# One of four weight sums made by an accumulating DMA in a two-layer decoder trunk

## The chip, the cores and the metric

The kernel runs on one core of a Trainium2 chip. The metric is device time in microseconds (us) of one execution. Of three timed runs of the kernel before, the median is 1965.33 us, the lowest 1965.3, the highest 1966.58. A profiled execution of the same program was recorded by the hardware profiler; all rows below are from it.

## What is computed

A trunk of two layers over 256 tokens of width 2048, in float32. Layer 0 mixes tokens by pooling and by a gated unit, layer 1 by a convolution; behind each stands a dense feed-forward block, and the change touches only these two blocks:

```python
def swiglu_ffn(x, norm_pre, w_gate, w_up, w_down, norm_post):
    h = rms_norm(x, norm_pre)
    a = jax.nn.silu(jnp.einsum('bsd,df->bsf', h, w_gate)) * jnp.einsum('bsd,df->bsf', h, w_up)
    y = jnp.einsum('bsf,fd->bsd', a, w_down)
    return x + rms_norm(y, norm_post)
```

The hidden width is 5632. Every float32 factor is cut into a high and a low part (`hi`, `lo`), and a product is made of three matrix products on TensorE: hi by hi, hi by lo, lo by hi.

## The kernel before

**Units and quads.** All weights lie in memory as units of 128 x 1024 float32 (512 KB), four units (s = 0 to 3) to a quad q. Four buffers (slots) hold them: `raw[:, s]` as loaded, `w_hi[:, s]` and `w_lo[:, s]` as split. A unit passes along this chain: SyncE (SP) loads it into `raw` (L459) and waits before that until the low part of the same slot of the quad before has been made; ScalarE (ACT) copies it into `w_hi` (L667), once TensorE is done with the same slot of the quad before (`units_used`); VectorE (DVE) makes `w_lo = raw - w_hi` (L1083, or L1085 with a gain); TensorE multiplies. Each slot of `raw` is one buffer deep, so the next load of a slot starts only when VectorE has finished with it.

**The feed-forward block.** Gate and up weights come in 11 chunks of four quads (42.16 us of the trace per chunk in the middle), the down weights in two halves (j = 0 and 1) of 11 quads each.

**Seven-product pairs.** In some quads the first two units are taken as a 2 x 2 block matrix, b11 and b12 the halves of `raw[:, 0]`, b21 and b22 those of `raw[:, 1]`, and multiplied in seven products in place of eight, by Strassen's scheme in Winograd's form (`fast_pair`, L1874 to 1880 of TensorE). In every layer these are quads 1 and 2 of the gate chunks 1 to 9 (18 pairs), quads 4 to 9 of the first half of the down weights and quads 2 to 9 of the second (6 and 8 pairs in a row): 32 pairs in a layer, 64 in all. Plain quads stand before each of the runs.

**The four weight sums.** For each pair `sum_units` makes on VectorE, each 128 x 512:

```python
after(nc.vector.tensor_tensor(t3, b12, b22, ALU.add))                              # L1330
nc.vector.tensor_tensor(b12, b11, b12, ALU.add).then_inc(raw_corner_ready, 1)      # L1331
after(nc.vector.tensor_tensor(t2, t3, b11, ALU.add))                               # L1332
nc.vector.tensor_tensor(t4, t2, b21, ALU.add).then_inc(raw_sum_ready, 1)           # L1333
```

`after` makes VectorE wait for its own result. The second sum overwrites b12 in `raw[:, 0]`, so ScalarE waits for it (`raw_corner_ready`) before it splits slot 0. The other three go to `raw_sum`, are split by L846 (ScalarE, `sum_hi`) and L1338 (VectorE, `sum_lo`), and are used by TensorE behind the products of slots 0 and 1.

**Order.** The order on every engine is written out by hand. On VectorE, in a run of down pairs it is: sums of quad q, split of slots 0 and 1, `lo_sums`, split of slots 2 and 3, sums of quad q + 1. In a gate chunk other work stands between: `close` (L1362), `hidden` (L1309), the transposes (L1314), `add_parts` (L1353 to 1356). GpSimd (POOL) issues a few DMAs (`load_post`, L565), makes small roots (L558) and, in the convolution alone, splits weights (L573); in the feed-forward blocks it has one DMA to issue, between the gate and the down weights.

Of the kernel before, what the change touches and what calls it, by code (L numbers as in the profile page):

```python
# [25 lines left out]
ALU = mybir.AluOpType  # L26
# [17 lines left out]
UNIT = 1024  # L44
# [137 lines left out]
def trunk(nc, d_x, d_xT, d_consts, d_units, d_vecs, d_taps, d_ident, d_bs, d_lng, d_lnb, d_bpw2, d_post, d_hid, d_out):  # L182
    with ExitStack() as ctx:
# [175 lines left out]
        hT_hi_ready = sem("hT_hi_ready")  # L359
        hT_lo_ready = sem("hT_lo_ready")  # L360

        raw_corner_ready = sem("raw_corner_ready")
        raw_sum_ready = sem("raw_sum_ready")
        sum_hi_ready = sem("sum_hi_ready")
        sum_lo_ready = sem("sum_lo_ready")
# [189 lines left out]
        def _(pool):  # L555
# [4 lines left out]
            def load_post(e):  # L560
# [3 lines left out]
                    pool.wait_ge(sum_lo_ready, LAYER_SUMS * (e // 2) + GATE_SUMS)  # L564
                pool.dma_start(gpost[:], d_post[e:e + 1, :].to_broadcast([P, D])).then_inc(post_landed, 16)  # L565

            def norm_in(b):
                for t in range(T):
                    inv_root(x_var_ready, 2 * b + t + 1, x_rs[:, t:t + 1], x_var[:, t, 1:2], x_rs_ready)
# [41 lines left out]
            pool.wait_ge(rs_spread, 1)  # L611
            load_post(0)
            norm_out(0)
            load_post(1)
            norm_out(1)

            wait_y(pool, 1, 1, 1)
# [23 lines left out]
            nc.gpsimd.memset(bias_rows[:].bitcast(F32), 0.0).then_inc(bias_cleared, 1)  # L641
            inv_root(cvar_ready, 1, crs[:], cvar[:, :, 1], crs_ready)
            norm_out(2)
            load_post(3)
            norm_out(3)


# [1 line left out]
        def _(act):  # L649
# [170 lines left out]
            def ffn(layer, q0, gain, par, e):  # L820
# [16 lines left out]

                def split_fast(q, n, raw_sum):

                    act.wait_ge(raw_corner_ready, n)  # L840
                    split(q, 0)
                    split(q, 1)
                    act.wait_ge(raw_sum_ready, n)
                    if n > 1:
                        act.wait_ge(sums_used, n - 1)
                    nc.scalar.activation(sum_hi[:], raw_sum, ACT.Copy).then_inc(sum_hi_ready, 1)  # L846
                    split(q, 2)
                    split(q, 3)
# [205 lines left out]
        def _(dve):  # L1054
# [249 lines left out]
            def ffn(layer, q0, gain, par, e):  # L1304
# [17 lines left out]
                def sum_units(q, n, raw_sum):  # L1322

                    if n > 1:
                        dve.wait_ge(sum_lo_ready, n - 1)
                    for s in range(2):
                        dve.wait_ge(raw_landed[s], landings(q, s) * 16)
                    b11, b12, b21, b22 = [raw[:, s, h * BANK:(h + 1) * BANK] for s in range(2) for h in range(2)]
                    t3, t2, t4 = [raw_sum[:, n * BANK:(n + 1) * BANK] for n in range(3)]
                    after(nc.vector.tensor_tensor(t3, b12, b22, ALU.add))  # L1330
                    nc.vector.tensor_tensor(b12, b11, b12, ALU.add).then_inc(raw_corner_ready, 1)  # L1331
                    after(nc.vector.tensor_tensor(t2, t3, b11, ALU.add))  # L1332
                    nc.vector.tensor_tensor(t4, t2, b21, ALU.add).then_inc(raw_sum_ready, 1)  # L1333

                def lo_sums(n, raw_sum, sum_lo):
# [816 lines left out]
```

## Time and profile before

| | |
|---|---|
| median of 3 timed runs | 1965.33 us |
| profiled execution, its own time | 1966.42 us |
| its span, first to last instruction | 1964.7 us (1.7 us lie around it) |
| TensorE busy | 1948.4 us, 99% of the span |
| VectorE busy | 1572.6 us, 80% |
| ScalarE busy | 1113.2 us, 57% |
| GpSimd busy | 200.4 us, 10% |
| mean granted TensorE clock | 0.999 |
| bytes moved | 408.13 MB, mean 208 GB/s |
| share of 16 DMA engines: loads by SP | 61.4% |
| share of 16 DMA engines: DMAs by GpSimd | 1.3% |

Times in the rows are microseconds from the start of the span, unless a column says ns. A row of the timeline gives start, duration, engine, line, operation, what it writes and reads, and in brackets how long its engine stood idle before it and what ended that. "DMA to landing" is the time from the issue of a DMA to the moment its semaphore says that all data is there.

### The profile page before, as it was taken

What the parts mean: (1) busy time and instruction counts of PE and PEld (TensorE: products, weight loads), DVE (VectorE), ACT (ScalarE), POOL (GpSimd) and SP (SyncE); (2) the same over time, 40 slices, a digit from 0 to 9 for tenths busy, and PEclk for the clock granted to TensorE, in tenths of its full rate; (3) what the DMA queues carried; (4) which work ended last, traced back from release to release, by engine and by line L of the source; (5) the groups of instructions that cost most, each with busy time, mean ns of one, the idle gap of its engine ahead of it and who ended that gap; (6) DMA issues with size and microseconds to landing.
All of it is one profiled execution on the core that took longest, in us unless ns stands there. A gap on an engine that the chain in (4) does not pass through costs nothing.

```text
span 1964.7 us, 26395 instructions
## 1 busy us (share of the span) xinstructions
PE 1948.4 (99%) x9678; PEld 1656.5 (84%) x9678; DVE 1572.6 (80%) x2033; ACT 1113.2 (57%) x1395; POOL 200.4 (10%) x124
## 2 busy tenths in 40 slices
PE   9999999999999999999999999999999999999998
PEld 7898888888888888888999988788888888888886
DVE  5755478888888868788699996688888888688787
ACT  6544465555555545555688876465555555455453
POOL 1000000000000000000489950000000000000000
PEclk9999999999999999999999999999999999999999
DMA  9645556667766766656355545466666677766564
GB/s 334 231 146 189 179 174 233 214 230 225 232 228 220 241 226 208 206 190 215 125 193 179 186 140 194 162 196 242 227 223 213 220 228 241 242 203 214 190 215 152
DMA packets 138011, 408.13 MB, mean 208 GB/s; under 512 B 15330, under 2 KB 38498, under 8 KB 137378
## 3 DMA queue, kind: packets, MB, share of 16 engines
q1 hardware_dynamic: 135796, 396.84, 61.4%
q0 software_dynamic: 2096, 9.70, 1.3%
q8 instruction: 76, 1.25, 0.3%
q14 instruction: 43, 0.35, 0.1%
HBM read 392.84 MB, written 13.63 MB: 207 GB/s over the span
## 4 chain that ended last, share of the span: by engine, by line
PE 98%; DVE 1%; ACT 0%; DMA 0%; issue 0%; POOL 0%; SPq 0%; DVEq 0%; ACTq 0%; POOLq 0%
PE acc L1688 68%; PE acc L1880 5%; PE acc L1879 5%; PE acc L1878 5%; PE acc L1699 4%; PE acc L1701 4%; PE acc L1700 4%; DMA raw<-in_units 0%; PE acc L2040 0%; PE acc L1992 0%; PE acc L1740 0%; PE acc L1738 0%; PE acc L2018 0%; DVE x L1119 0%; DVE xT_lo L1129 0%
## 5 line engine op out<-in xcount | busy, mean ns | idle before, releaser
L667 ACT ACTIVATE w_hi<-raw 128x1024 fp32r<-128x1024 f32 x480 | 502.2, 1058 | 491.4 <-PE acc L1688 275.0
L1083 DVE TENSOR_TENSOR w_lo<-raw,w_hi 128x1024 fp32r<-128x1024 f32 x412 | 493.7, 1218 | 146.5 <-ACT w_hi L667 144.9
L1085 DVE SCALAR_TENSOR_TENSOR w_lo<-raw,vecs,w_hi 128x1024 fp32r<-128x1024 f32 x222 | 282.2, 1282 | 160.5 <-ACT w_hi L667 160.1
L667 ACT ACTIVATE w_hi<-raw,vecs 128x1024 fp32r<-128x1024 f32 x222 | 254.9, 1152 | 249.8 <-PE acc L1688 169.7
L1688 PE MATMUL acc<-w_hi,xT_hi 128*128 128x512 f32 x1240 | 383.4, 390 | 2.3 <-DVE w_lo L1085 1.8
L1688 PE MATMUL acc<-w_lo,xT_hi 128*128 128x512 f32 x1240 | 381.9, 389 | 0.0
L1688 PE MATMUL acc<-w_hi,xT_lo 128*128 128x512 f32 x1240 | 381.8, 389 | 0.0
L1688 PEld LDWEIGHTS acc<-w_hi,xT_hi 128*128 128x128 f32 x1240 | 231.7, 188 | 52.4 <-issue 3.5
L1688 PEld LDWEIGHTS acc<-w_lo,xT_hi 128*128 128x128 f32 x1240 | 232.8, 188 | 48.6
L1688 PEld LDWEIGHTS acc<-w_hi,xT_lo 128*128 128x128 f32 x1240 | 232.8, 188 | 48.5
L1699 PE MATMUL acc<-xT_hi,w_hi 128*128 128x256 f32 x640 | 181.2, 283 | 0.0
L1700 PE MATMUL acc<-xT_lo,w_hi 128*128 128x256 f32 x640 | 181.1, 283 | 0.0
L1701 PE MATMUL acc<-xT_hi,w_lo 128*128 128x256 f32 x640 | 181.1, 283 | 0.0
L573 POOL TENSOR_TENSOR w_lo<-raw,w_hi 128x1024 fp32r<-128x1024 f32 x68 | 162.7, 2415 | 17.7 <-ACT w_hi L667 17.7
L1688 PE MATMUL acc<-w_hi,hT_hi 128*128 128x512 f32 x480 | 148.6, 389 | 0.0
L1688 PE MATMUL acc<-w_hi,hT_lo 128*128 128x512 f32 x480 | 148.5, 389 | 0.0
L1688 PE MATMUL acc<-w_lo,hT_hi 128*128 128x512 f32 x480 | 148.4, 389 | 0.0
L1700 PEld LDWEIGHTS acc<-xT_lo,w_hi 128*128 128x128 f32 x640 | 122.9, 192 | 0.0
L1699 PEld LDWEIGHTS acc<-xT_hi,w_hi 128*128 128x128 f32 x640 | 122.9, 192 | 0.0
L1701 PEld LDWEIGHTS acc<-xT_hi,w_lo 128*128 128x128 f32 x640 | 122.9, 192 | 0.0
L1541 DVE SCALAR_TENSOR_TENSOR acc<-gated,taps,acc 128x256 f32<-128x256 f32 x270 | 114.7, 478 | 1.2 <-ACT acc L965 1.2
L1688 PEld LDWEIGHTS acc<-w_hi,hT_hi 128*128 128x128 f32 x480 | 89.9, 188 | 19.1 <-issue 0.5
(274 smaller groups left out, 2704.5 us busy)
## 6 DMA issues: line engine op xcount, KB each, us to landing
raw<-in_units SPq DMA_DIRECT2D x702, 512.0 KB, 4.2
hid_turned_blocks<-tok SPq DMA_DIRECT2D x44, 256.0 KB, 4.1
tok<-hid_turned_blocks SPq DMA_DIRECT2D x176, 64.0 KB, 2.1
gpost<-in_post POOLq DMA_DIRECT2D x4, 1024.0 KB, 8.4
x<-in_x POOLq DMA_DIRECT2D x4, 512.0 KB, 9.4
c_raw<-in_consts POOLq DMA_DIRECT2D x4, 512.0 KB, 7.3
out<-x SPq DMA_DIRECT2D x8, 256.0 KB, 2.8
xT_raw<-in_xT SPq DMA_DIRECT2D x3, 512.0 KB, 8.1
```

Of the source, the lines that this page charges most:

```text
L573: nc.gpsimd.tensor_tensor(w_lo[:, s, :], raw[:, s, :], w_hi[:, s, :], ALU.subtract).then_inc(lo_ready_pool, 1)
L667: nc.scalar.activation(w_hi[:, s, :], raw[:, s, :], ACT.Copy, scale=scale).then_inc(hi_ready, 1)
L1083: ins = nc.vector.tensor_tensor(w_lo[:, s, :], raw[:, s, :], w_hi[:, s, :], ALU.subtract)
L1085: ins = nc.vector.scalar_tensor_tensor(w_lo[:, s, :], raw[:, s, :], vecs[:, gain:gain + 1], w_hi[:, s, :], ALU.mult, ALU.subtract)
L1541: nc.vector.scalar_tensor_tensor(out, gated[:, n % RING, j:j + SEQ], taps[:, n, j:j + 1], m, ALU.mult, ALU.add).then_inc(tap_done, 1)
L1688: last = mm(acc[:, 4 * par + 2 * t + h, :], xs, ws[:, s, h * BANK:(h + 1) * BANK], start=start and ws is w_hi and xs is xh, stop=stop and ...
L1699: mm(out, wh, xT_hi[:, k, :], start=start and half == 0, stop=False, skip_group_check=True)
L1700: mm(out, wh, xT_lo[:, k, :], start=False, stop=False, skip_group_check=True)
L1701: return mm(out, wl, xT_hi[:, k, :], start=False, stop=stop, skip_group_check=True)
L1878: mm(acc[:, bank, :], a_hi, b_hi, start=start, stop=False, skip_group_check=resumed)
L1879: mm(acc[:, bank, :], a_hi, b_lo, start=False, stop=False, skip_group_check=resumed)
L1880: return mm(acc[:, bank, :], a_lo, b_hi, start=False, stop=stop, skip_group_check=resumed)
```

## The change

The sum b11 + b12 is no longer made by VectorE. GpSimd waits until `raw[:, 0]` has landed and issues a DMA that reads b11 again from memory (128 x 512, 256 KB) and adds it onto b12 in `raw[:, 0]` in place. ScalarE and VectorE wait for that DMA (`corner_landed`). VectorE makes the other three sums from it: t2 = (b11 + b12) + b22, then t3 = t2 - b11 and t4 = t2 + b21.

```diff
+            def add_corner(q, n):
+                pool.wait_ge(raw_landed[0], landings(q, 0) * 16)
+                pool.dma_start(raw[:, 0, BANK:UNIT], d_units[q * 4, :, 0:BANK], accum_op=ALU.add).then_inc(corner_landed, 16)
+
+            def ffn(layer, q0):
+                for i in FAST_CHUNKS:
+                    for c in FAST_QUADS:
+                        add_corner(q0 + 4 * i + c, gate_sum(layer, i, c))
+                load_post(2 * layer + 1)
+                for j in range(2):
+                    for c in FAST_DOWN[j]:
+                        add_corner(q0 + Q_FF + j * FFC + c, down_sum(layer, j, c))
...
-            load_post(1)
+            ffn(0, Q_F0)
             norm_out(1)
...
-            load_post(3)
+            ffn(1, Q_F1)
             norm_out(3)
...
                 def split_fast(q, n, raw_sum):
-                    act.wait_ge(raw_corner_ready, n)
+                    act.wait_ge(corner_landed, n * 16)
                     split(q, 0)
...
-                    after(nc.vector.tensor_tensor(t3, b12, b22, ALU.add))
-                    nc.vector.tensor_tensor(b12, b11, b12, ALU.add).then_inc(raw_corner_ready, 1)
-                    after(nc.vector.tensor_tensor(t2, t3, b11, ALU.add))
+                    dve.wait_ge(corner_landed, n * 16)
+                    after(nc.vector.tensor_tensor(t2, b12, b22, ALU.add))
+                    nc.vector.tensor_tensor(t3, t2, b11, ALU.subtract)
                     nc.vector.tensor_tensor(t4, t2, b21, ALU.add).then_inc(raw_sum_ready, 1)
```

On VectorE, in a run of down pairs, from the sums of one pair to those of the next, this stood before (`down_raw_sum` holds the three sums, `down_sum_lo` their low parts; in brackets the semaphores waited for):

```order
L1330 TENSOR_TENSOR down_raw_sum<-raw 128x512 [waits raw_landed1,raw_landed0,sum_lo_ready]
L1331 TENSOR_TENSOR raw<-raw 128x512 [waits dve_step]
L1332 TENSOR_TENSOR down_raw_sum<-down_raw_sum,raw 128x512
L1333 TENSOR_TENSOR down_raw_sum<-down_raw_sum,raw 128x512 [waits dve_step]
L1083 TENSOR_TENSOR w_lo<-raw,w_hi 128x1024 [waits hi_ready] x2
L1338 TENSOR_TENSOR down_sum_lo<-down_raw_sum,sum_hi 128x1536 [waits sum_hi_ready]
L1083 TENSOR_TENSOR w_lo<-raw,w_hi 128x1024 [waits hi_ready] x2
```

and now (line numbers are 15 higher from here on):

```order
L1346 TENSOR_TENSOR down_raw_sum<-raw 128x512 [waits raw_landed1,corner_landed,raw_landed0,sum_lo_ready]
L1347 TENSOR_TENSOR down_raw_sum<-down_raw_sum,raw 128x512 [waits dve_step]
L1348 TENSOR_TENSOR down_raw_sum<-down_raw_sum,raw 128x512
L1098 TENSOR_TENSOR w_lo<-raw,w_hi 128x1024 [waits hi_ready] x2
L1353 TENSOR_TENSOR down_sum_lo<-down_raw_sum,sum_hi 128x1536 [waits sum_hi_ready]
L1098 TENSOR_TENSOR w_lo<-raw,w_hi 128x1024 [waits hi_ready] x2
```

One operation has gone, one of two waits of VectorE for its own result has gone with it, and the first sum waits for a further DMA.

On GpSimd, around the first feed-forward block, this stood before, from the roots of the norm ahead of it to the roots behind it:

```order
L558 TENSOR_TENSOR y_rs<-y_var,pow_exp 128x1 [waits y_var_ready] x2
L558 TENSOR_TENSOR x_rs<-x_var,pow_exp 128x1 [waits x_var_ready] x2
L565 DMA gpost<-in_post 128x2048 [waits sum_lo_ready,y_gained]
L558 TENSOR_TENSOR y_rs<-y_var,pow_exp 128x1 [waits y_var_ready]
L558 TENSOR_TENSOR x_rs<-x_var,pow_exp 128x1 [waits x_var_ready]
```

and now:

```order
L558 TENSOR_TENSOR y_rs<-y_var,pow_exp 128x1 [waits y_var_ready] x2
L558 TENSOR_TENSOR x_rs<-x_var,pow_exp 128x1 [waits x_var_ready] x2
L570 DMA raw<-in_units 128x512 [waits raw_landed0] x18
L565 DMA gpost<-in_post 128x2048 [waits sum_lo_ready,y_gained]
L570 DMA raw<-in_units 128x512 [waits raw_landed0] x14
L558 TENSOR_TENSOR y_rs<-y_var,pow_exp 128x1 [waits y_var_ready]
L558 TENSOR_TENSOR x_rs<-x_var,pow_exp 128x1 [waits x_var_ready]
```

Eighteen accumulating DMAs stand ahead of the one that was there and fourteen behind it; the second block has the same.

## Rows read from the trace of the kernel before

**Rows 1.** The page, part 1: busy us (share of span) and instructions.

```profile
PE 1948.4 (99%) x9678; PEld 1656.5 (84%) x9678; DVE 1572.6 (80%) x2033; ACT 1113.2 (57%) x1395; POOL 200.4 (10%) x124
```

**Rows 2.** Waits of TensorE: who waited, for whom, us, times, longest.

```profile
PE acc L1688 <- DVE w_lo L1085: 1.8, 1, 1.8
```

**Rows 3.** Source view of L1331, the sum that goes.

```profile
L1331 DVE TENSOR_TENSOR raw<-raw x64: 691/692/694, 301.8 to 1928.4; 128x512 f32<-128x512 f32 x64
```

**Rows 4.** Timeline of VectorE, one pair of the first down run.

```profile
794.51 0.69 DVE L1330 TENSOR_TENSOR down_raw_sum<-raw 128x512 f32<-128x512 f32 x1
...
797.16 2.35 DVE L1083 TENSOR_TENSOR w_lo<-raw,w_hi 128x1024 fp32r<-128x1024 f32 x2
...
804.71 0.69 DVE L1330 TENSOR_TENSOR down_raw_sum<-raw 128x512 f32<-128x512 f32 x1
```

**Rows 5.** SyncE there: the issue of slot 0's next load, and its landing.

```profile
798.56 0.33 SPq L459 DMA_DIRECT2D raw<-in_units  x1
...
DMA to landing us min/median/max: 3.1/3.1/3.1
```

**Rows 6.** GpSimd's DMAs, source views of L608 (256 KB) and L565 (1 MB).

```profile
L608 POOL DMA_DIRECT2D bs<-in_bs x1: 617/617/617, 64.4 to 64.4; - x1
...
DMA to landing us min/median/max: 6.2/6.2/6.2
...
L565 POOL DMA_DIRECT2D gpost<-in_post x4: 538/582/595, 75.6 to 1663.6; - x4
...
DMA to landing us min/median/max: 6.2/8.4/9.5
```

**Rows 7.** Windows: stretch and us, busy us by engine, clock, DMA share, GB/s.

```profile
1663.00:1673.00 10.00, 10.00 (x46) 8.29 (x45) 8.43 (x10) 4.79 (x7) 0.59 (x1) 1.00 0.97 359
64.00:72.00 8.00, 8.00 (x37) 6.64 (x36) 7.89 (x9) 4.34 (x4) 2.66 (x5) 1.00 0.74 242
755.00:806.00 51.00, 51.00 (x227) 42.23 (x226) 45.81 (x48) 27.32 (x25) 0.00 (x0) 1.00 0.65 207
```

**Rows 8.** Timelines of VectorE and TensorE, first pair of both runs of layer 0.

```profile
757.72 2.35 DVE L1083 TENSOR_TENSOR w_lo<-raw,w_hi 128x1024 fp32r<-128x1024 f32 x2
...
761.41 0.39 PE L1878 MATMUL acc<-w_hi,hT_hi 128*128 128x512 f32 x1
...
851.93 2.35 DVE L1083 TENSOR_TENSOR w_lo<-raw,w_hi 128x1024 fp32r<-128x1024 f32 x2
...
855.25 0.39 PE L1878 MATMUL acc<-w_hi,hT_hi 128*128 128x512 f32 x1
```

**Rows 9.** Timeline of VectorE and TensorE, gate chunk 6 of layer 0.

```profile
499.02 1.28 DVE L1085 SCALAR_TENSOR_TENSOR w_lo<-raw,vecs,w_hi 128x1024 fp32r<-128x1024 f32 x1
...
512.24 2.35 DVE L1083 TENSOR_TENSOR w_lo<-raw,w_hi 128x1024 fp32r<-128x1024 f32 x2
...
523.61 2.35 DVE L1083 TENSOR_TENSOR w_lo<-raw,w_hi 128x1024 fp32r<-128x1024 f32 x2
525.88 1.75 DVE L1338 TENSOR_TENSOR gate_sum_lo<-gpost,sum_hi 128x1536 fp32r<-128x1536 f32 x1
...
526.81 0.39 PE L1878 MATMUL acc<-w_hi,xT_hi 128*128 128x512 f32 x1
...
541.18 1.28 DVE L1085 SCALAR_TENSOR_TENSOR w_lo<-raw,vecs,w_hi 128x1024 fp32r<-128x1024 f32 x1 [1.16 <-ACT w_hi L667]
```

**Rows 10.** Source view of L459 at 500.3, the load ahead of that pair.

```profile
DMA to landing us min/median/max: 4.5/4.5/4.5
```

**Rows 11.** Windows: that chunk, and its end behind the second pair.

```profile
508.38:550.54 42.16, 42.16 (x188) 34.91 (x187) 36.38 (x41) 23.12 (x23) 0.00 (x0) 1.00 0.69 226
524.80:542.46 17.66, 17.66 (x80) 14.62 (x79) 15.12 (x16) 10.41 (x11) 0.00 (x0) 1.00 0.76 248
```

**Rows 12.** Timeline of GpSimd: the fourth of four DMAs in a row.

```profile
32.86 0.54 POOL L596 DMA_DIRECT2D x<-in_x  x1 [6.98 <-issue]
```

More of the change, by code:

```diff
@@ L360, in trunk @@
         hT_lo_ready = sem("hT_lo_ready")
-        raw_corner_ready = sem("raw_corner_ready")
+        corner_landed = sem("corner_landed")
         raw_sum_ready = sem("raw_sum_ready")
```

## Prediction

> **What bounds the kernel now.** The page comes first: TensorE is busy 1948.4 of 1964.7 us, VectorE 1572.6 [rows 1]. Then TensorE's waits: the longest of them in the feed-forward products is one of 1.8 us [rows 2]; in the middle of the down weights TensorE is busy 51.00 of 51.00 us [rows 7]. So TensorE sets the time, and an operation taken off VectorE shortens nothing on the path. What can change the time is a weight part that comes later than TensorE wants it. The views to read for that are the timelines around a pair: when VectorE ends a low part, when TensorE starts on it, and what the next load of that slot waits for.
>
> **What goes.** 64 sums of 0.69 us [rows 3], 44 us of VectorE, and with each one of two waits for its own result. The four sums take 2.65 us up to the split behind them [rows 4], the three that stay about 2.0. On the path this is worth nothing, since TensorE doesn't wait there [rows 2]; it counts only as 0.65 us of slack gained per pair. A real gain would need TensorE to wait for VectorE somewhere in these blocks, and it doesn't.
>
> **What comes.** In each pair, between the landing of slot 0 and the first sum, stands a DMA that GpSimd issues, 64 in all. Call the time from its issue to its landing X. GpSimd itself is free: it has nothing else to do in these blocks but one load of gains, which it issues between the gate and the down pairs. Behind the new wait on VectorE stand the other sums, the splits of all four slots and, through them, SyncE's next loads and TensorE; behind that on ScalarE stand the high parts of the quad. The added bytes, 64 x 256 KB or 16.8 MB, go onto 408 MB, at a DMA share of 0.65 where the pairs stand [rows 7]; they are felt only as part of X.
>
> **The loop of slot 0 in a run of down pairs.** The slot is one buffer deep, so these steps follow one another: the low part of slot 0 ends (half of the 2.35 us behind 797.16, so at 798.4), SyncE issues the next load at 798.56, it lands 3.1 us later [rows 4, 5]; I take 0.2 and 3.2, since other loads of the run take a little more. Then GpSimd wakes and VectorE wakes behind it, 0.1 us each by estimate, half of what SyncE takes from the low part's end to its issue [rows 4, 5]; the DMA takes X, three sums take 2.0 and the next low part 1.2 [rows 4]. The loop is 0.2 + 3.2 + 0.1 + X + 0.1 + 2.0 + 1.2 = 6.8 + X. TensorE needs 10.20 us per pair, the distance of the two first sums at 794.51 and 804.71 [rows 4]. From X = 3.4 on the loop is longer than TensorE's work. Before, the sums followed the landing without X, and the loop was covered.
>
> How much of it TensorE sees: at the first pair of a run the low part of slot 0 ends at 757.72 + 1.2 = 758.9 and TensorE takes it up at 761.41, 2.5 us later; in the second run it is 853.1 and 855.25, 2.1 us [rows 8]. With the 0.65 us gained that is 3.1 and 2.8. I take the first pair of a run as on time, since a plain quad stands ahead of it. The run of six then costs 5 x (X - 3.4) - 3.1, the run of eight 7 x (X - 3.4) - 2.8, and two layers 24X - 93.4. It is zero up to about X = 3.9.
>
> **The gate chunks.** Here other work of VectorE stands between the pairs, and there is more room. In one chunk low part 0 of the quads ends at 500.3, 513.4, 524.8 and, a chunk on, 542.5; the chunk takes 42.16 us [rows 9, 11]. With the DMA, from the first to the second: 4.5 of load, issued as that low part ends [rows 9, 10], + 0.2 + X + 2.0 + 1.2 for two `close` + 1.2 = 9.1 + X, against 13.1. From the second to the third: 3.2 + 0.2 + X + 2.0 + 1.2 = 6.6 + X, against 11.4. For the rest VectorE has 15.1 us of work in 17.66 [rows 11]. The sum is 30.8 + 2X, and it reaches 42.16 at X = 5.7. A single delay is absorbed up to 1.9 us: the low sums end at 527.63 and are wanted at 526.81 + 12 x 0.225 = 529.5, with 0.225 us a product from 227 in 51.00 us [rows 7, 9].
>
> **The size of X.** No accumulating DMA is in the trace. The nearest row by size, shape and queue is the 256 KB load of L608: 6.2 us [rows 6], at a DMA share of 0.74 [rows 7], with two larger loads behind it on its own queue. The other bound comes from the fastest 1 MB load of L565, also 6.2 us [rows 6]: at 359 GB/s, the most that a window shows [rows 7], its bytes take 2.9 us, so 3.3 are fixed; a quarter of the bytes adds 0.7, and twice that, as the destination is read too, 1.5, which gives 4.8. The slowest row is 9.5 [rows 6], a megabyte beside a DMA share of 0.97. I take 5.8, nearer to the row of the same size than to the scaled one.
>
> The Trainium skill says otherwise: its page "DMA: Bandwidth & Descriptors", section "Anatomy of one DMA — SWDGE (gpsimd) path", fits such a DMA as 2.0 us plus the bytes at 436 GB/s, an estimate of 2.6 us here, and by it X would stay below 3.4 and the change would cost nothing. The trace does not agree where it can be compared: 6.2 against 2.6 for 256 KB, and 6.2 to 9.5 against 4.4 for 1 MB.
>
> **The sum at X = 5.8.** Down runs: 24 x 5.8 - 93.4 = 45.8 us. Gate: a chunk's loop is 42.4, 0.24 more than TensorE's 42.16; at the second pair the delay is (14.9 - 13.1) + (12.4 - 11.4) = 2.8 in the first such chunk, 0.9 beyond the slack, and eight more chunks add 8 x 0.24 = 1.9; so 2.8 a layer, 5.6 in all. Together 51 us onto the profiled execution's 1966.4 (its span and 1.7 around it), which is 1.1 us above the median; on the median of 1965.3 that is 2016 us, 2.6% slower. Where the stalls go: TensorE waits for low part 0 of nearly every down pair but the first ones, about 2.4 us at a time.
>
> At other sizes, by the same two sums: X = 4.8 gives 22 us and no loss in the gate, 1987; X = 6.2 gives 55 + 20 = 75, 2040; X = 7.4 gives 84 + 64 = 148, 2113.
>
> **Rivals.**
> First, it is not slower: the DMA lands within 3.9 us, the slot's loop stays under TensorE's 10.20 (and the 0.65 gained helps), and nothing on the path moves: 1965, within 0.2%. For it: 256 KB is a small part of what these engines move, and the 3.3 us taken as fixed come from a difference, not from a row. Against it: none of GpSimd's loads in rows 6 is under 6.2 us, and even the scaled one is 4.8. The Trainium skill's 2.6 us, cited above, would give this case.
>
> Second, it is much slower: the accumulation makes X 8 us and more. Adding in place has no row; each of 128 rows has to be read, added and written. Also, the fourth of four DMAs in a row stood 6.98 us on GpSimd with nothing to wait for in the program [rows 12], so the room for such DMAs is small, and one that needs more of it might go in two parts. At the slowest row, X = 9.5, the down runs give 24 x 9.5 - 93.4 = 135, and the gate a loop of 49.8, 7.6 a chunk, with the first delay some 69 a layer, 139 in all: 2239. Against it: at the pairs single DMAs stand 10 us and more apart, and 256 KB beside a share of 0.65 is not 1 MB beside 0.97.
>
> Third, the price of TensorE's pauses: the granted clock is 1.00 in all the windows [rows 7, 11], and in none does TensorE pause by 2.4 us in every 12.6. If the clock fell in the down runs, each per cent of the mean would be 20 us more. It goes with the second rival.
>
> Fourth, faster: it would have to come from traffic or VectorE's load slowing TensorE now, and TensorE's 51.00 of 51.00 [rows 7] leaves no place for it.
>
> **How the numbers follow.** The forecast, X between 4 and 7.4, has 0.71; not slower 0.12; much slower 0.14; faster 0.03. About 0.2% is what a measurement of this kernel can tell from no change. So faster by more than that 0.03, within it 0.12, slower 0.85. The range goes from X = 4.6 (17 us, 1982) to X = 7.4 (2113): below it are the not-slower and faster cases with 0.15 and a little of the forecast, above it a part of the second rival; with the forecast's own spread that leaves about 2 in 10 out.
>
> **What would show it.** In the profile of the changed kernel: the new DMAs' median from issue to landing is X, near 5.8, and the whole sum stands on it. The first sum of a pair is shown as waiting for that DMA, in nearly all down pairs. TensorE's waits for low parts come to some 50 us, most of them in the four down runs, at the products of slot 0, with pairs 12 to 13 us apart there; in gate chunks the period stays near 42.2 to 42.5. VectorE's busy time falls by 44 us, TensorE's stays at 1948. It is wrong if the DMA lands in under 4 us, if TensorE's waits stand elsewhere (at the sums' products or in the gate chunks), or if the loads of slot 0 themselves take clearly more than 3.2 us beside the new traffic: then the loop is longer than its X says.

## The result and the profile after

The changed kernel takes 2135.64 us (median of three, 2123.38 to 2143.4) against 1965.33: the ratio is 1.0851, with a 95% interval of 1.0829 to 1.0874. That is 8.5% slower, some 170 us, where 51 were forecast. The direction was right and the size was not: 2135.64 lies above the range's upper end of 2113. The profiled execution of the changed kernel took 2143.4 us, its span 2141.3; the span before was 1964.7, so the traces differ by 176.6 us.

The page of the changed kernel, part 1 (to be read against [rows 1]), and from part 4 the shares of the chain that ended last:

```profile
PE 2007.0 (94%) x9678; PEld 1677.6 (78%) x9678; DVE 1529.5 (71%) x1969; ACT 1110.8 (52%) x1395; POOL 256.0 (12%) x188
...
PE 48%; DMA 28%; DVE 17%; issue 3%; ACT 2%; SPq 2%; POOL 0%; DVEq 0%; ACTq 0%; POOLq 0%
```

VectorE is 43 us lighter, as foreseen (1572.6 before), and it was worth nothing. The chain of the kernel before was 98% TensorE; now half of it is not TensorE's: 28% is transfers, 17% VectorE. TensorE stands idle for 134.3 us (16.3 before), and is busy for 58.6 us longer with the same 9678 products, some of which ran at a lower granted clock. One such stretch, 3.4 us in the first run of six down pairs (stretch and us; busy us of TensorE, its weight loads, VectorE, ScalarE, GpSimd; clock, DMA share, GB/s):

```profile
861.60:865.00 3.40, 3.40 (x10) 2.62 (x9) 3.40 (x3) 0.65 (x1) 0.09 (x1) 0.50 0.84 270
```

TensorE's waits in the changed kernel (for whom: us, times, longest), the answer to [rows 2]:

```profile
PE acc L1893 <- DVE w_lo L1098: 106.0, 44, 5.1
PE acc L1703 <- DVE w_lo L1100: 12.8, 10, 3.6
```

The first row is TensorE at slot 0 of a pair. It has 44 waits, of which the 28 down pairs can be no more than 28: the gate waits too, against the forecast.

The new DMA, in the source view of its line, with its time from issue to landing, which the prediction called X:

```profile
L570 POOL DMA_DIRECT2D raw<-in_units x64: 845/865/917, 298.3 to 2100.4; - x64
...
DMA to landing us min/median/max: 3.6/6.6/7.9
```

X was taken at 5.8. Its median is 6.6, and it is no constant: 3.6 to 7.9.

**Where the time went.** The start of each pair's first product on TensorE, in this trace and in the one before, gives the delay that has come up by then. Its growth over each stretch, in us:

| kernel | gate, layer 0 | run of six | run of eight | gate, layer 1 | run of six | run of eight | ratio to before |
|---|---|---|---|---|---|---|---|
| changed | 45.5 | 17.8 | 27.5 | 34.9 | 17.6 | 26.4 | 1.0851 |

The four down runs cost 89.3 (forecast 45.8), the two gates 80.4 (forecast 5.6), the rest of the program 7. So two things are to be explained: a down run that is twice as dear, and a gate that was forecast nearly free.

The loop of a down pair can be read piece by piece. The chain of waits of the changed kernel in a down run of layer 0, one pair (start us, us, what it is):

```profile
959.81 4.58 DMA raw<-in_units
964.39 0.35 issue
964.74 7.43 DMA raw<-in_units
...
972.29 0.70 DVE down_raw_sum L1346
...
973.02 0.69 DVE down_raw_sum L1347
973.71 0.60 DVE down_raw_sum L1348
974.31 1.15 DVE w_lo L1098
...
975.63 3.31 DMA raw<-in_units
```

No piece of it is TensorE's. Slot 0's load takes 4.58 us, GpSimd starts the new DMA 0.35 later, X is 7.43, then come the three sums and the low part, and SyncE issues the next load: 15.82 us from load to load, where TensorE needs 10.20 [rows 4]. This is the loop that the prediction drew, with larger terms.

The same view in a gate chunk of layer 0, which held the surprise:

```profile
476.46 5.34 DMA raw<-in_units
481.79 0.35 issue
482.14 7.20 DMA raw<-in_units
...
493.74 1.22 DVE w_lo L1098
...
499.08 0.63 DVE tok L1329
...
499.73 5.72 DMA hid_turned_blocks<-tok
...
505.47 0.32 SPq L515
...
509.71 0.43 SPq L515
...
510.66 4.70 DMA raw<-in_units
...
515.38 1.16 ACT w_hi L682
...
520.50 3.59 DVE w_lo L1100 x3
...
524.11 5.39 DMA raw<-in_units
```

From the load of 476.46 to that of 524.11 a chunk takes 47.65 us, against 42.16 [rows 11], and again nothing in it is TensorE's. (That is the chunk read: over a whole gate about a seventh of this chain is TensorE's in layer 0, and a third in layer 1.) The first half is the first pair's loop. The second half is something that the prediction left out: the hidden values' round trip. VectorE transposes them (L1329), SyncE stores them to device memory (L506, 5.7 us; a median of 4.1 in the kernel before), then issues eight fetches (L515, 0.3 to 1.5 us each), and only then, in program order, the loads of the chunk's fourth quad.

In the kernel before, the chain over such a chunk (508 to 551) is TensorE's alone, by line:

```profile
by line: PE acc L1688 78.0%; PE acc L1878 7.4%; PE acc L1879 7.4%; PE acc L1880 7.4%
```

Split by the ends of the low part 0 of the quads, chunks 3 to 9, means in us:

| stretch | before | predicted at X = 5.8 | changed, layer 0 | layer 1 |
|---|---|---|---|---|
| quad 0 to first pair | 13.2 | 14.9 | 17.3 | 16.3 |
| first to second pair | 11.4 | 12.4 | 11.0 | 11.6 |
| second pair to next quad 0 | 17.7 | 15.1 | 19.2 | 18.7 |
| chunk | 42.2 | 42.4 | 47.5 | 46.6 |
| X of the first, second pair | – | 5.8, 5.8 | 7.1, 4.0 | 6.6, 4.4 |

**When X is short and when long.** The 64 DMAs can be sorted by how soon behind each SyncE issues its next 512 KB load. Two of a chunk, in the queues of the changed kernel (start us, us, queue; GpSimd's two DMAs, then SyncE's next load behind each):

```profile
482.14 0.88 POOL L570 DMA_DIRECT2D raw<-in_units  x1 [31.02 <-DMA raw<-in_units]
497.58 0.86 POOL L570 DMA_DIRECT2D raw<-in_units  x1 [14.56 <-DMA raw<-in_units]
...
482.82 0.33 SPq L459 DMA_DIRECT2D raw<-in_units  x1
...
499.11 0.33 SPq L459 DMA_DIRECT2D raw<-in_units  x1
```

Behind the first the load follows after 0.7 us, and X is 7.2. Behind the second it follows after 1.5, and X is 3.7. Over all 64: where the next load comes within 1.4 us, 43 DMAs have a median X of 7.05 (4.05 to 7.86); where it comes later, 21 have 4.4 (3.6 to 6.79). The loads already on the way when GpSimd issues count as well: with one of them and none within 1.4 us behind, 19 DMAs have 4.02 (3.6 to 5.05), with one and one behind, 26 have 6.89, and with two, the 19 others, X is 5.87 or more. SyncE's loads come thick when the slots come free together, that is, when the loop is already late. Lateness makes X long, and a long X keeps the loop late. By itself that is a reading of one trace; `hold_loads` below tests whether it is the loads.

### The profile page after: what moved, and what is told of

Same layout as the page of the kernel before. It is cut to its first block, busy times and chain, and to the rows that moved or that the text cites. A ratio compares the mean times of both kernels' runs of the same rounds, so it can differ in the third digit from the quotient of the medians.

```text
span 2141.3 us, 26440 instructions
## 1 busy us (share of the span) xinstructions
PE 2007.0 (94%) x9678; PEld 1677.6 (78%) x9678; DVE 1529.5 (71%) x1969; ACT 1110.8 (52%) x1395; POOL 256.0 (12%) x188
## 3 DMA queue, kind: packets, MB, share of 16 engines
q0 software_dynamic: 11312, 26.48, 6.1%
## 4 chain that ended last, share of the span: by engine, by line
PE 48%; DMA 28%; DVE 17%; issue 3%; ACT 2%; SPq 2%; POOL 0%; DVEq 0%; ACTq 0%; POOLq 0%
PE acc L1703 31%; DMA raw<-in_units 26%; DVE w_lo L1098 4%; PE acc L1714 3%; PE acc L1716 3%; PE acc L1715 3%; DVE w_lo L1100 3%; DMA hid_turned_blocks<-tok 2%; ACT w_hi L682 1%; PE acc L1893 1%; SPq L515 1%; PE acc L1894 1%; PE acc L1895 1%; DVE down_raw_sum L1346 1%; DVE down_raw_sum L1347 1%
## 5 line engine op out<-in xcount | busy, mean ns | idle before, releaser
L682 ACT ACTIVATE w_hi<-raw 128x1024 fp32r<-128x1024 f32 x480 | 495.8, 1054 | 664.8 <-DMA raw<-in_units 436.5
L1703 PE MATMUL acc<-w_hi,xT_hi 128*128 128x512 f32 x1240 | 386.4, 393 | 14.5 <-DVE w_lo L1100 12.8
L570 POOL DMA_DIRECT2D raw<-in_units x64 | 55.4, 866 | 1367.4 <-DMA raw<-in_units 1367.4
L588 POOL TENSOR_TENSOR w_lo<-raw,w_hi 128x1024 fp32r<-128x1024 f32 x68 | 162.7, 2415 | 17.7 <-ACT w_hi L682 17.7
L1346 DVE TENSOR_TENSOR down_raw_sum<-raw 128x512 f32<-128x512 f32 x28 | 19.4, 693 | 146.5 <-DMA raw<-in_units 146.4
```

The source lines that it names most:

```text
L570: pool.dma_start(raw[:, 0, BANK:UNIT], d_units[q * 4, :, 0:BANK], accum_op=ALU.add).then_inc(corner_landed, 16)
L588: nc.gpsimd.tensor_tensor(w_lo[:, s, :], raw[:, s, :], w_hi[:, s, :], ALU.subtract).then_inc(lo_ready_pool, 1)
L682: nc.scalar.activation(w_hi[:, s, :], raw[:, s, :], ACT.Copy, scale=scale).then_inc(hi_ready, 1)
L1346: after(nc.vector.tensor_tensor(t2, b12, b22, ALU.add))
L1703: last = mm(acc[:, 4 * par + 2 * t + h, :], xs, ws[:, s, h * BANK:(h + 1) * BANK], start=start and ws is w_hi and xs is xh, stop=stop and ...
```

## The experiments

Each row is read as the table above: growth of the delay against before by stretch, in us, with the ratio of its times to the kernel before, timed on the same chip, and its 95% interval.

| kernel | gate, layer 0 | run of six | run of eight | gate, layer 1 | run of six | run of eight | ratio |
|---|---|---|---|---|---|---|---|
| down_only | −1.0 | 17.1 | 27.6 | 0.0 | 16.0 | 23.0 | 1.0464 [1.0446, 1.0482] |
| gate_only | 39.0 | 0.0 | 0.0 | 33.9 | 0.0 | 0.0 | 1.0355 [1.0336, 1.0374] |
| gate_traffic | 1.5 | 0.0 | 0.0 | 0.2 | 0.0 | 0.0 | 1.0019 [1.0010, 1.0029] |
| second_buffer | 40.2 | 0.0 | 23.8 | 35.2 | 0.0 | 23.1 | 1.0623 [1.0605, 1.0640] |
| hold_loads | 17.8 | 2.0 | 6.2 | 14.5 | 2.8 | 3.8 | 1.0250 [1.0233, 1.0267] |
| plain_copy | 8.2 | 9.8 | 14.3 | 16.1 | 6.7 | 14.2 | 1.0430 [1.0413, 1.0448] |
| eighth | 0.5 | 10.3 | 16.8 | 11.5 | 8.0 | 14.3 | 1.0309 [1.0292, 1.0326] |
| loads_first | 55.4 | 16.4 | 26.8 | 52.8 | 13.2 | 25.2 | 1.1032 [1.1014, 1.1051] |
| values_late | 39.5 | 18.5 | 26.6 | 38.5 | 15.6 | 26.4 | 1.0903 [1.0871, 1.0935] |
| hidden_late | 7.3 | 18.2 | 24.3 | 21.9 | 16.2 | 25.0 | 1.0548 [1.0527, 1.0570] |
| hold_and_late | 1.4 | 1.5 | 5.3 | 2.9 | 3.2 | 4.6 | 1.0153 [1.0135, 1.0172] |
| before_late | 1.9 | 0.0 | 0.0 | 0.2 | 0.0 | 0.0 | 0.9997 [0.9987, 1.0006] |

**Two halves: down_only and gate_only.** In the first the DMA makes the sum in the 28 down pairs alone and VectorE makes all four sums of the gate pairs, as before; in the second it is the other way round. The edit, `by_dma` being `at >= GATE_SUMS` or `at < GATE_SUMS`:

```diff
+                if not by_dma(n):
+                    return
                 pool.wait_ge(raw_landed[0], landings(q, 0) * 16)
...
+                    if not by_dma(count):
+                        after(nc.vector.tensor_tensor(t3, b12, b22, ALU.add))
+                        nc.vector.tensor_tensor(b12, b11, b12, ALU.add).then_inc(raw_corner_ready, 1)
+                        after(nc.vector.tensor_tensor(t2, t3, b11, ALU.add))
+                    else:
+                        dve.wait_ge(corner_landed, dma_count(count) * 16)
```

> The DMA makes the corner sum in the 28 down pairs alone; in the 36 gate pairs VectorE makes it as before. Theory A (the wait for the DMA sits in the loop of slot 0): the runs of six lose some 18 us each, those of eight 27, the gate nothing: 1965 + 90 = 2055 us, with VectorE's idle time ahead of the first down sum some 145 us. Rival B (the added traffic slows the other transfers, whoever waits for the DMA): a share by bytes, 28 of 64 of the 168 us lost, 2039, with losses in the gate chunks too.

> The DMA makes the corner sum in the 36 gate pairs alone; in the down pairs VectorE makes it as before. Theory A: the gate chunks lose some 4.5 us each of 18, the down runs nothing: 1965 + 82 = 2047 us, and this and the kernel with the DMA in the down pairs alone add up to the whole loss of 168. Rival B: 36 of 64 of the 168, 2060.

Measured: 2058.52 us (+93) and 2037.55 (+72). Their sum, +165, is nearly the whole loss of 167 to 170, and each half keeps most of its own stretches' loss (83.7 of 89.3 us, 72.9 of 80.4) while the other's falls to nothing. down_only lies 3 us above theory A's time, gate_only 9 below. So the two losses are separate in the main, and what happens in the gate isn't a late start of the down runs or the reverse.

**The traffic alone: gate_traffic.** The 36 DMAs of the gate pairs go to a part of `gpost` that is free there. Nothing waits for them but the next of their kind, and VectorE makes all four sums.

```diff
-                pool.dma_start(raw[:, 0, BANK:UNIT], d_units[q * 4, :, 0:BANK], accum_op=ALU.add).then_inc(corner_landed, 16)
+                pool.dma_start(gpost[:, 3 * BANK:D], d_units[q * 4, :, 0:BANK], accum_op=ALU.add).then_inc(corner_landed, 16)
```

> The accumulating DMAs of the 36 gate pairs are issued at the same moments with the same bytes, but onto a spare 128 x 512 place; VectorE makes all four sums as before and nobody waits but GpSimd itself, ahead of its next DMA. None in the down pairs. Theory A: 1965 to 1970 us, since TensorE's waits come from the wait for the DMA. Rival B: near the kernel that waits for it in the gate, 2040 to 2060. A half-way result would be the share of the traffic.

Measured: 1968.54 us, ratio 1.0019. The page's DMA issues of that kernel (count, KB each, median us from issue to landing):

```profile
gpost<-in_units POOLq DMA_DIRECT2D x36, 256.0 KB, 5.4
```

The same transfers, as slow as in gate_only (5.5), cost 3 to 4 us when nobody waits for them. In the gate the bytes aren't the loss; the wait is. This run also shows the limit of the sorting above: by the next load alone the medians are 6.04 and 5.38, hardly apart; by the loads on the way at the issue they are 3.77 with one (18 DMAs) and 5.91 with two (18).

**Is it the slot's one buffer? second_buffer.** In three quads of the run of six (5, 7, 9) slot 0's load goes to another place, `tok`, which is free there, so that it can start while the pair before still uses slot 0. The DMA is the same.

```diff
+        raw_at = lambda q, s: raw_other if s == 0 and other(q) else raw[:, s, :]
...
+                    back = 2 if other(q) or other(q - 1) else 1
...
+                    sp.wait_ge(lo_ready, lo_count(q - back, 0, pool))
+                    sp.dma_start(raw_at(q, 0), d_units[q * 4]).then_inc(landed_at(q, 0), 16)
```

> The changed kernel, but in the two runs of six down pairs slot 0 of every second quad is loaded into another buffer (a tile that is free there), so that its load and its DMA can start a quad earlier; all DMAs and waits stay. Theory A: the runs of six lose under 5 us each in place of 18, the runs of eight and the gate lose as before: 2133 - 28 = 2105 us. Rival B, or one by which the DMA itself or VectorE's order costs the time: 2133 as it is.

Measured: 2088.52 us. Both runs of six lose 0.0 us (17.8 and 17.6 in the changed kernel); everything else keeps most of its loss. The forecast was short of that gain. The window of the run of six of layer 0, in the columns of the one above, has TensorE busy throughout:

```profile
802.00:852.00 50.00, 50.00 (x223) 41.39 (x222) 41.26 (x41) 28.34 (x25) 3.44 (x4) 1.00 0.80 234
```

X fell there too, to 5.1 in the mean (6.5 in the changed kernel), but by the prediction's sum a run of six would still lose 5 us at 5.1, so the shorter X alone isn't the gain. The DMA's own time can thus be hidden whole once the load ahead of it isn't in the same loop: the down loss is the loop of the one buffer, as the prediction drew it.

**Is X long because of the loads beside it? hold_loads.** SyncE holds the loads of slots 2 and 3 of a down pair's quad, and of the first gate pair's, until the DMA has landed.

```diff
+                    if s == 2 and hold is not None:
+                        sp.wait_ge(corner_landed, 16 * hold)
                     sp.wait_ge(lo_ready, lo_count(q - 1, s, after_pool))
                     load(q, s)
```

> The changed kernel, but SyncE holds the loads of slots 2 and 3 of a down pair's quad, and of the first pair of a gate chunk, until the accumulating DMA of that pair has landed; nothing else differs. Theory A1 (the DMA is long because it shares the DMA engines with the two 512 KB loads that are issued around it): its time falls from 6.6 us to some 4, as it is where it runs alone (3.6 to 4.5 at the second pairs of the gate chunks); the loop of slot 0 becomes 11 us, the down runs lose some 8 in all in place of 90 and the gate some 45 in place of 75: 2018 us. Rival C (the accumulation itself takes that long): the DMA stays above 6 us and the time at 2133 or above.

Measured: 2016.47 us, 119 less than the changed kernel, with loads that start later. GpSimd's DMA and SyncE's loads behind it, in the first pair of a gate chunk of this kernel:

```profile
472.08 0.88 POOL L580 DMA_DIRECT2D raw<-in_units  x1 [30.94 <-DMA raw<-in_units]
...
475.76 0.81 SPq L459 DMA_DIRECT2D raw<-in_units  x2
```

and its page's DMA issues:

```profile
raw<-in_units POOLq DMA_DIRECT2D x64, 256.0 KB, 3.8
```

The two loads wait for the landing, 3.7 us after the issue, and the median X falls from 6.6 to 3.8. The sorting by the next load holds here as well: 59 DMAs with a load more than 1.4 us behind have 3.81, the other five 6.4. VectorE's work isn't the cause: in the down pairs it is busy for as much of the 0.9 us behind the issue as in the changed kernel (84% against 86%). So most of X's excess is the loads of slots 2 and 3 beside it. In the down runs of the changed kernel mostly both follow the DMA within 1.6 us, or one stands just ahead and one just behind; this run holds both and doesn't separate them. The total came as expected (2016 against 2018), its parts did not: the down runs lose 14.8 instead of 89.3, where 8 were expected, and the gates 32.3, where 45 were.

**What is the accumulation's share? plain_copy and eighth.** In the first the DMA copies the block and adds nothing, so the sum is left out; in the second it adds 64 of the 512 columns, 32 KB instead of 256, and the rest of that sum is left out.

```diff
-                pool.dma_start(raw[:, 0, BANK:UNIT], d_units[q * 4, :, 0:BANK], accum_op=ALU.add).then_inc(corner_landed, 16)
+                pool.dma_start(raw[:, 0, BANK:UNIT], d_units[q * 4, :, 0:BANK]).then_inc(corner_landed, 16)
```

```diff
+                pool.dma_start(raw[:, 0, BANK:BANK + 64], d_units[q * 4, :, 0:64], accum_op=ALU.add).then_inc(corner_landed, 16)
```

> The same DMA as a plain copy: the same bytes, places and waits, but b12 is overwritten by b11 in place of being added to, so the addition is left out of the computation. Theory A1: the DMA still takes 5.5 us or more beside the loads, 2080 to 2130 us. Rival C: it falls to 4 us and the time under 2000.

> The accumulating DMA on the first 64 of 512 columns alone, 32 KB in place of 256; the other columns of that sum are left out of the computation. If the bytes of this DMA are what takes the time, it falls to 3 us and the kernel to about 1970. If it is the path through GpSimd and the queue behind other transfers, it stays above 4.5 us and the kernel above 2020. I expect 4 us and 2000.

Measured: 2050.58 and 2028.36 us. The first lies between its two theories, and neither has it right alone. The second meets the condition named for the path and the queue behind other transfers (X above 4.5, the kernel above 2020), though the bytes count too, as the table shows. The page of plain_copy, its DMA queue (packets, MB, share) and issues:

```profile
q0 software_dynamic: 7216, 26.48, 4.1%
...
raw<-in_units POOLq DMA_DIRECT2D x64, 256.0 KB, 4.9
```

The page of eighth, issues:

```profile
raw<-in_units POOLq DMA_DIRECT2D x64, 32.0 KB, 4.9
```

Sorted as above by the next load, the medians are:

| us | next load within 1.4 us | later |
|---|---|---|
| adding, 256 KB (changed) | 7.05 | 4.4 (3.81 in hold_loads) |
| copying, 256 KB | 5.19 | 3.42 |
| adding, 32 KB | 5.15 | 2.68 |

A load close behind goes with 1.8 to 3.2 us more. Adding instead of copying costs 1.9 us with one close behind (7.05 against 5.19). Without one, the like cases are those with one load on the way and none close behind: 4.02 adding, 3.24 copying, 2.64 for the eighth, so adding costs 0.8 there and seven eighths of the bytes 1.4 (1.9 with a load close behind). No single term makes X long; the crowding is the largest, and accumulation and bytes weigh more in a crowd.

The gates of these two runs say something more. The hidden values' round trip stands in its old place in both. In eighth, with X at 4.4 and 2.5 in a chunk of layer 0, that gate loses 0.5 us; in plain_copy, with a mean X of 4.0 and 4.2 in the two gates, they lose 8.2 and 16.1, where the prediction saw no loss up to 5.7. So the round trip costs where X has made the chunk late, and the chunk is late at a smaller X than the prediction's sum had it.

**What stands in the gate's third stretch? loads_first, values_late, hidden_late.** Between the second pair and the next chunk stand, in program order, SyncE's fetch ahead of quad 3's loads, and on ScalarE and VectorE the two halves of the fetched values (`hi_hid`, `lo_hid`) ahead of quad 3's splits. The first theory was that the loads behind the fetch are late, so loads_first puts two of them ahead of it:

```diff
+                    load_quad(i * 4 + (q0 + 3), pool, (0, 1))
                     fetch_hidden(i - 1, layer)
-                    load_quad(i * 4 + (q0 + 3), pool)
+                    load_quad(i * 4 + (q0 + 3), pool, (2, 3))
```

> The changed kernel, but in a gate chunk SyncE issues the first two loads of quad 3 ahead of the eight small loads that fetch the hidden values, and not behind them. Theory A2 (in the gate chunks the stretch behind the second pair runs through the round trip of the hidden values and SyncE's queue, since the loads of quad 3 wait behind it): quad 3 starts 1.5 to 3 us earlier, 18 chunks: 2133 - 40 = 2093 us. Rival (that stretch is set by VectorE's work or TensorE): 2133 unchanged, or slower, as the fetch is now later.

Measured: 2168.51 us, 33 slower than the changed kernel: the theory falls as stated, and the time is on the side that the rival named (slower, as the fetch is later). The chain of waits of loads_first at the end of a chunk says why:

```profile
508.24 2.28 DVE w_lo L1099 x2
...
510.92 0.43 SPq L515
...
515.12 3.59 DMA tok<-hid_turned_blocks
...
519.27 1.15 ACT w_hi L683
...
525.57 3.60 DVE w_lo L1101 x3
...
529.19 4.77 DMA raw<-in_units
```

The loads are no longer in the chain, the fetch is: it now starts behind the second of them, 1.5 us after the second pair's low part 0 (0.9 in the changed kernel's chunk above), each of the eight lands in 4.1 us in the median instead of 2.1, beside the loads that now go ahead, and ScalarE may not split quad 3 before it has taken the fetched values. So the other half was tried alone, values_late: the fetch stays ahead, ScalarE's and VectorE's work on the values moves behind quad 3's splits.

```diff
-                        if c == 2:
+                        if c == 3:
                             hi_hid(i - 1, 0)
...
-                    lo_hid(i - 1, 0)
-                    lo_hid(i - 1, 1)
                     split(q + 3, 0, gain + 4)
...
                     split(q + 3, 3, gain + 7)
+                    lo_hid(i - 1, 0)
+                    lo_hid(i - 1, 1)
```

> Half of hidden_late: ScalarE's and VectorE's halves of the fetched values move behind quad 3's splits, but SyncE keeps the eight fetches ahead of quad 3's loads, as in the changed kernel. loads_first was the other half (the loads ahead, the engines' work in its old place) and was slower. Theory A4 (two legs run side by side from the landed store to quad 3's first split: SyncE's eight fetches, 4.7 us, and then the load that lands 3.7 us later, at 513.9 in the chunk read; and the fetched values on ScalarE and VectorE, done at 513.1): taking one leg alone leaves the other, which ended within 1 us of it, so the gate still loses about 35 to 45 us a layer less at most 1 us a chunk: 2110 to 2136 us. Rival B (what counted was ScalarE and VectorE standing at the fetched values, and SyncE's order was beside it): as hidden_late, 2070 to 2087.

Measured: 2140.97 us, no better than the changed kernel and 5 above theory A4's range. Its chain goes through the other leg, SyncE's eight issues and then the load:

```profile
496.86 5.94 DMA hid_turned_blocks<-tok
...
502.82 0.32 SPq L515
...
507.43 3.48 DMA raw<-in_units
...
510.93 1.16 ACT w_hi L682
```

hidden_late moves both: values_late's edit, and the fetch behind all four loads.

```diff
-                    fetch_hidden(i - 1, layer)
                     load_quad(i * 4 + (q0 + 3), pool)
+                    fetch_hidden(i - 1, layer)
```

> The changed kernel with the round trip of the hidden values taken out of the way of a gate chunk's fourth quad: SyncE issues the eight fetches behind all four loads of quad 3 (one chunk's fetch, nothing else, moves), ScalarE makes the high part of the fetched values behind its fourth split of quad 3, VectorE the low part behind its fourth split of quad 3. loads_first moved the loads alone and made the gate longer, because ScalarE and VectorE still stood at the fetched values ahead of quad 3. Theory A3 (the round trip, lengthened by the slower store, stands in the one path slot-0 loop -> quad 3 -> next chunk): the third stretch of a gate chunk falls from 19.5 to about 15.5 us, a chunk to 17.4 + 10.7 + 15.5 = 43.6 against 42.2 of TensorE, so a layer's gate loses about 12 to 15 us instead of 45.5 and 34.9; the runs of down pairs stay at about 18 and 27: 2075 us in all (2060 to 2090). Rival B (the gate's loss is contention of transfers or the lower clock, and the place of the round trip is beside it): the gate still loses over 30 us a layer and the time stays at 2120 to 2140.

Measured: 2077.8 us, where 2075 was expected and 2120 to 2140 by the rival. The gates lose 7.3 and 21.9 us instead of 45.5 and 34.9, the down runs keep their loss. In layer 0 the gate loses nothing from its fifth pair on, and TensorE doesn't pause. The window of one such chunk of hidden_late, in the same columns:

```profile
468.00:510.00 42.00, 42.00 (x187) 34.79 (x186) 35.36 (x39) 23.28 (x23) 1.74 (x2) 1.00 0.79 236
```

The way there was only partly the expected one. I had expected the first stretch to stay at 17.4 and the third to fall to 15.5. In layer 0 the first fell to 12.8: once the chunk was on time, SyncE's next load came 1.7 to 2.0 us behind the first pair's DMA again, and its X fell to 4.7; the third, 18.7, is now TensorE's own. In layer 1 X stayed at 6.4 and a chunk at 44.7; why that layer didn't get back on time stays open.

**Both repairs, and a control: hold_and_late, before_late.** hidden_late's move made in hold_loads, and made in the kernel before. The edits are those already shown.

> The same move of the round trip, in hold_loads, which lost 17.8 and 14.5 us in the two gates and 15 in the down runs (2016.5 us). Theory A3: with the transfer at 3.8 to 5 us and the third stretch near 15.5 a chunk is 14.5 + 10.5 + 15.5 = 40.5, under TensorE's 42.2, so the gates lose 0 to 4 us each: 1980 to 1990 us, what is left lying in the down runs. Rival B: the gates keep their 14 to 18 us: 2010 to 2018. Neither expects less than before, since TensorE there is busy through 99% of the span.

> The kernel before with the same move of the round trip and nothing else, as a control: there TensorE has no wait at quad 3 to give back, so the time stays within 0.2% of before (1963 to 1969 us). If it came out shorter, hidden_late's gain would not be a repair of the changed kernel's loss; if it came out longer, the move has a price of its own that hidden_late's time contains.

Measured: 1996.09 us, 6 above the expected range, and 1966.15. The control moves nothing (0.9997), so the move repairs the changed kernel and has neither price nor gain in the kernel before. The page of hold_and_late, part 1:

```profile
PE 1954.5 (98%) x9678; PEld 1654.1 (83%) x9678; DVE 1532.0 (77%) x1969; ACT 1118.0 (56%) x1395; POOL 255.7 (13%) x188
```

TensorE is back at 1954.5 us, with 98% of the span. Of the 170 us of loss 140 are gone. The profiled execution, the fastest of the four (1989.34 to 2000.45), lies 22.6 us behind that of before: 14.6 in the down runs, 4.3 in the gates, 3.7 in the steps between them. No kernel here beats the one before, and none of these could be expected to: TensorE there is busy for 99% of the span [rows 1].

## Why the prediction was wrong, step by step

- **What bounds the kernel, and what goes.** Right. 43.1 us came off VectorE (44 foreseen) and bought nothing.
- **The loop of slot 0 in the down runs.** Right as a mechanism, mis-sized in three terms. The mean over the four runs, pair to pair, is 14.1 to 14.4 us against 12.6 predicted: X 6.9 (5.8 taken), from slot 0's landing to GpSimd's issue 0.38 (0.1 taken), the load 3.4 to 3.7 (3.2 taken), everything behind the DMA 3.28 (3.3). Over the 24 pairs that count this is 26 us for X, 7 for GpSimd's wake, some 8 for the load: 45.8 + 41 = 87, where the trace has 89.3. second_buffer shows that it is this loop: with the load out of it, the same DMAs cost nothing.
- **The size of X.** The failed choice. At hand were a scaled 4.8 and rows of 6.2 and 9.5 [rows 6], and I took a value between the first two, as a constant. Those rows were further from the case than the prediction said: by the program, L608 spreads one row of 2 KB over the 128 partitions and L565 one of 8 KB, while the new DMA reads 256 KB. X is no one size: about 4 (3.8 in hold_loads) with one load on the way and none close behind, about 7 with one close behind. The prediction named "other loads of the run" only for slot 0's own load and counted the added bytes "as part of X", but did not look at what SyncE would issue in the first microsecond behind the DMA. It could have been seen: in the trace of before, slot 0's load of [rows 5] lands at 801.7, and SyncE issues its next load at 802.5.
- **The Trainium skill's figure.** Its page "DMA: Bandwidth & Descriptors", section "Anatomy of one DMA — SWDGE (gpsimd) path", gives 2.0 us and the bytes at 436 GB/s, an estimate of 2.6 us for 256 KB. The runs don't reach it: a plain copy with no load close behind took 3.42 us in the median (2.8 at the least over all 64), the accumulating one 3.81 in hold_loads (3.6 at the least). No run has such a DMA with no 512 KB load on the way and none close behind. The same page's "Queues, rings and completion order" has each DMA engine take turns between the queues that have work for it; the crowded times agree in direction, and no run here shows the turns themselves.
- **The gate chunks.** The step that failed by most: 5.6 us were forecast, 80.4 came. With the measured X, the 0.28 more of GpSimd's wake and the predicted third stretch, a chunk of layer 0 would be (9.1 + 7.1 + 0.3) + (6.6 + 4.0 + 0.3) + 15.1 = 42.5, nearly free still. It is 47.5, and 4.1 of the 5.0 us that are missing lie in the third stretch. "For the rest VectorE has 15.1 us of work in 17.66" took the sum of one engine's work for the length of the stretch. In the trace of before, that stretch had slack and its other chain, transposes, store, fetch, then quad 3, lay hidden under TensorE; when the chunk is late, that chain starts late and is what the next chunk waits for. hidden_late takes it out and the gates' loss falls from 80.4 to 29.2; eighth leaves it in and shortens X, and layer 0's gate loses 0.5, so the loss takes both; loads_first and values_late, each with one of its two legs, show that moving one alone gives nothing: in the chunk read, quad 3's first load landed at 513.9 and VectorE was done with the fetched values at 513.1. That the store itself took 5.7 us instead of 4.1 belongs to it.
- **The first rival, not slower,** needed X under 3.9. hold_loads has X = 3.8 in the median (4.0 in the mean of its down pairs) and still loses 14.8 us in the down runs and 32.3 in the gates. The threshold was too high: with the measured loop of 7.4 + X in place of 6.8 + X the down runs' sum is zero at about X = 3.3, and it gives 17 us at 4.0. **The second,** X of 8 and more, did not come: the longest was 7.9.
- **The third, TensorE's clock.** It happened, without the second rival: the granted clock was at the lower of its two levels (1.2 GHz) for some 99 us of the span (4.4 before), and its mean was 0.977 against 0.999. All but the last of these 23 stretches stand behind a pause of TensorE of 1.8 to 5.1 us. TensorE's busy time grew by 58.6 us. That is not a second loss beside the loops where they bind: in both chains shown above no piece is TensorE's, and a product that runs slower there only fills time in which TensorE would have waited. Elsewhere it is small: in the chain that ended last, TensorE's pieces within these stretches come to 32 us, which at the upper level would take about half, so some 16 us, an estimate from that chain alone. No run took the clock away and left the loops; with the loops shortened in hold_and_late it was at 0.996 to 0.999.
- **What was to show it right or wrong.** Two of the three signs for "wrong" came: TensorE waited in the gate chunks, and slot 0's load took clearly more than 3.2 us in six of those 24 pairs (4.2 to 4.6). Of what it expected to see, VectorE's 44 us came; TensorE's waits for low parts were 119 us where some 50 were named, the down pairs stood 14 us apart where 12 to 13 were, and TensorE's busy time did not stay at 1948.

## What to carry to other kernels

A DMA put into a loop of one buffer costs its time from issue to landing, and that time must be taken as of the place: look which loads are still on the way at its issue and which the other queue issues in the first two microseconds behind it, in the state that the loop will be in once it is late. When a stretch gets less room, its new length is that of the longest chain through it, stores, fetches and queued issues included, not one engine's sum of work; follow the chain in the old trace even where it is covered. Holding back transfers that nobody needs yet can be worth more than starting them early: it took 119 us off here.

## What the runs showed of the hardware that was not expected

- A 256 KB accumulating DMA of GpSimd takes 4.4 us (3.8 in hold_loads) with no 512 KB load issued within 1.4 us behind it and 7.05 with one; a copy of the same bytes 3.42 and 5.19. A second load already on the way at its issue goes with more as well: 5.91 against 3.77 in gate_traffic.
- One eighth of the bytes (32 KB) still takes 5.15 us with a load close behind, and 2.68 without: half of it goes with the neighbour.
- GpSimd issues such a DMA 0.35 to 0.44 us after the landing that it waits for, and the issue itself takes 0.865 us (0.546 for the plain copy of the same bytes); VectorE starts 0.12 us after the landing that it waits for.
- In the packets of GpSimd's queue, adding shows as 11312 against 7216 for copying, with the same 26.48 MB.
